# A step's key page load ahead of its value page load, and bias rows spread over four steps

## The chip, the core and the metric

The kernel runs on one core of a Trainium2 chip. The metric is device time in microseconds (us), the median of several runs. The engines are TensorE (PE; its weight loads are shown apart as PEld), VectorE (DVE), ScalarE (ACT), GpSimd (POOL) and SyncE (SP), which here does nothing but issue DMAs in the order of its own queue. An engine executes its instructions in order; engines and DMAs meet at semaphores.

## What is computed

One inference step of a two-layer decoder: a pooling mixer, then a "forgetting attention" layer. A prompt of 1024 tokens attends to itself, and 8 samples with 4 new tokens each attend to 2048 past rows of a paged cache plus their own new rows. The part that the change touches is the second attention, in the reference:

```python
def gather_pages(cache, page_table):
    g = cache[page_table]
    return g.reshape((g.shape[0], g.shape[1] * g.shape[2]) + g.shape[3:])

def forget_attend(q, q_idx, k, v, fk, fq):
    s = jnp.einsum('bqhd,bkhd->bhqk', q, k, preferred_element_type=jnp.float32) * (HEAD_DIM ** -0.5)
    s = s + (jnp.transpose(fq, (0, 2, 1))[..., :, None] - jnp.transpose(fk, (0, 2, 1))[..., None, :])
    mask = jnp.arange(k.shape[1])[None, :] <= q_idx[:, None]
    s = jnp.where(mask, s, NEG)
    p = jax.nn.softmax(s, axis=-1)
    return jnp.einsum('bhqk,bkhd->bqhd', p.astype(v.dtype), v)
```

There are 16 heads of 64 and 16 pages of 128 rows for each sample, all in float32. A page is 128 x 1024 elements, 512 KB, for keys and as much for values; 128 pages of each are read.

## The kernel before

A front stage (about two thirds of the time) does the first layer and the projections. Then `stage_attention` runs prompt and sample attention side by side in one list of steps, `STEPS` = 151. In step s PE transposes key page s (`turn_K`, L1966), multiplies the probabilities of page s - 22 with its values (`page_values`, L2005; `V0` = 22), and does a quarter of a prompt round: transposing probabilities (L1923), scores (L1913), values (L1940), norms (L1953). After every fourth page it scores four pages at once (`page_scores`, L1984), and DVE adds the forget bias to them (`page_rows`, L2258). Samples take 16 steps each (`UN`), and a pair of prompt heads takes 16 too; so the work repeats with a period of 16 steps. Steps 0 to 127 turn pages; the value products go on to step 149. After that the output product follows (L2066).

Key pages lie in a ring of `KR` = 3 buffers, value pages in one of `VR` = 4. All loads are issued by SP in one fixed order, made by sorting a list `loads` of (time in steps, what, index). Each load waits on SP for its buffer: a key load for the transposes of the page that was in it (`s_Kt`), a value load for the value products of the page four back (`s_pv`), a bias row group for DVE (`s_rowe`). What stands behind a waiting load in the list waits with it. Before "K" and "V" loads SP reads the page number from the page table (`TENSOR_LOAD` and `ISA` at L1747, L1748).

In the list, the key load for page t has the time t - 2.7 and the value load for page t the time t + 17.6. So in step n the queue has the value load of page n - 18 (time n - 0.4), then prompt loads if any (q, k, nF, Vt, z: 512 KB each, six in 16 steps), then in every fourth step the bias rows of a group j (time 4j - 4.9; four DMAs at L1761, one for each quarter of the heads, 32 KB each as read), then the key load of page n + 3 (time n + 0.3). Near the end seven loads of output weights (L1781) and two of stored rows (L1767) go in between.

Of the kernel before, what the change touches and what calls it, by code (L numbers as in the profile page):

```python
# [31 lines left out]
NT = 4  # L32
# [14 lines left out]
NH = 16  # L47
# [5 lines left out]
NR = NH * NT  # L53
# [7 lines left out]
VR = 4  # L61
QUAD = 32
# [3 lines left out]
def rows_of(i):  # L66

    return P if i < QB else NS
# [44 lines left out]
def build(nc, x_prompt, x_sample, state_pool, cache_k, cache_v, cache_logf, page_table, c_prompt,  # L113
# [26 lines left out]
    def sem(name):  # L140
        stage_sems.append(nc.alloc_semaphore(name))
        return stage_sems[-1]
# [13 lines left out]
    def scratch(name, shape):  # L156
        return nc.dram_tensor(name, shape, F32, kind="Internal").ap()
# [10 lines left out]
    G_d = scratch("G_d", (NB * NH, PAST + NS))  # L168
# [44 lines left out]
    B = early.take("B", [P, 2, PAST + NS])  # L213
# [1315 lines left out]
    def stage_attention():  # L1529
# [4 lines left out]
        HG, QUAD = 4, 32  # L1534
        GC = D // HG
        KG = 4
# [34 lines left out]
        V = Arena(V_at).take("V", [P, VR, D])  # L1571
# [41 lines left out]
        V0 = UN + 6  # L1613
# [54 lines left out]
        s_qst, s_B = sem("s_qst"), [sem(f"s_B{i}") for i in range(4)]  # L1668
# [21 lines left out]
        def page_was(t):  # L1690

            return t % KR if t < AHEAD + KR else t - KR
# [3 lines left out]
        loads = []  # L1696
        for t in range(PAGES):
            if t >= AHEAD:
                loads.append((page_was(t) + 0.3, "K", t))
            loads.append((t + V0 - VR - 0.4, "V", t))  # L1700
        for p in range(NP):
            for n, what in enumerate(("q", "k", "nF0", "nF1", "Vt", "z")):
                if p == 0 and what != "z":
                    continue
                loads.append((PL + UN * p - 20 + 2 * n, what, p))
        for j in range(NGR, PAGES // KG):
            loads.append((KG * j - 4.9, "B", j))
        loads.append((9.5, "set", 0))
        for k, at in enumerate((129.3, 132.3, 134.3, 136.3, 138.3, 140.3, 142.3)):
            loads.append((at, "W", k))  # L1710
# [4 lines left out]
        with nc.Block() as block:  # L1715
            @block.sync
            def _(sp):
                def query_load(p, what):
                    i = p % 2
                    if p >= 2:  # L1720
                        sp.wait_ge(s_S, 12 * (p - 1))
                    src, dst = (qT_d, qT) if what == "q" else (kT_d, kT)
                    sp.dma_start(dst[:, i], src[p, :, 0:SEQ]).then_inc(s_qk[i], 16)

                def forget_load(p, h):
                    i = p % 2
                    if p >= 2:
                        sp.wait_ge(s_bias, 24 * (p - 1))
                    sp.dma_start(nF[:, i, h], negF_d[2 * p + h:2 * p + h + 1, :].broadcast_to([P, SEQ])).then_inc(
                        s_nF[i], 16)  # L1730

                def gate_load(p):
                    i = p % 2
                    if p >= 2:
                        sp.wait_ge(s_gate, 4 * (p - 1))
                    sp.dma_start(zT[:, i], zT_d[p, :, 0:SEQ]).then_inc(s_z[i], 16)

                def value_load(p):
                    i = p % 2
                    if p >= 2:  # L1740
                        sp.wait_ge(s_O, 12 * (p - 1))
                    sp.dma_start(Vt[:, i], vp[:, :, p * P:(p + 1) * P]).then_inc(s_Vt[i], 16)

                reg = sp.alloc_register("page5")

                def page(t):
                    sp.reg_load(reg, pt[0:1, t:t + 1])  # L1747
                    return bass.ds(sp.snap(reg, min_val=0, max_val=n_phys - 1), 1)  # L1748

                def bias_load(j):  # L1750

                    bq, g = j // NGR, j % NGR
                    if bq == 1:
                        sp.wait_ge(s_ones, 1)
                    sp.wait_ge(s_rowe, j - NGR + 1)
                    if g == NGR - 1 and bq >= 2:
                        sp.wait_ge(s_side_read, sides_before[UN * (bq - 1)] + 1)
                    n0, n1 = KG * g * P, PAST + NS if g == NGR - 1 else KG * (g + 1) * P
                    for q in range(HG):
                        at = bq * NH + q * NH // HG  # L1760
                        sp.dma_start(B[q * QUAD:q * QUAD + NR // HG, bq % 2, n0:n1],  # L1761
                                     G_d[at:at + NH // HG, n0:n1].unsqueeze(1).broadcast_to([NH // HG, NT, n1 - n0])).then_inc(
                            s_B[j % 4], 16)

                def gated_load(k):
                    sp.wait_ge(s_ogd[k % 2], 16 * (k // 2 + 1))
                    sp.dma_start(og_in[k][:, :], og_d[k, :, 0:SEQ]).then_inc(s_ogin[k], 16)  # L1767

                for _, what, t in loads:
                    if what in ("q", "k"):  # L1770
                        query_load(t, what)
                    elif what in ("nF0", "nF1"):
                        forget_load(t, int(what[-1]))
                    elif what == "z":
                        gate_load(t)
                    elif what == "set":
                        sp.dma_start(z_s[:, :, :], zT_d[:, :, SEQ:T].rearrange("k p n -> p k n")).then_inc(s_set, 16)
                        sp.dma_start(v_s[:, :], vs).then_inc(s_set, 16)
                    elif what == "W":
                        sp.wait_ge(s_sc, PAGES // KG)  # L1780
                        sp.dma_start(raw[t][:, :], b_out_w[0][t * P:(t + 1) * P, :]).then_inc(s_raw[t], 16)  # L1781
                    elif what == "O":
                        sp.wait_ge(s_sc, PAGES // KG)
                        gated_load(t)
                    elif what == "Vt":
                        value_load(t)
                    elif what == "B":
                        bias_load(t)
                    elif what == "K":
                        sp.wait_ge(s_Kt, page_was(t) + 1)  # L1790
                        sp.dma_start(K[:, t % KR], k_rows[page(t)].rearrange("a k n -> (a k) n")).then_inc(
                            s_K[t % KR], 16)
                    else:
                        if t >= VR:
                            sp.wait_ge(s_pv, t - VR + 1)
                        else:
                            sp.wait_ge(s_Kt, KR + t + 1)
                        sp.dma_start(V[:, t % VR], v_rows[page(t)].rearrange("a k n -> (a k) n")).then_inc(
                            s_V[t % VR], 16)

                sp.wait_ge(s_pv, PAGES)
                for k in range(EARLY, STORED):
                    gated_load(k)
                sp.wait_ge(s_first_hi, 1)
                sp.wait_ge(s_first_lo, 1)
                sp.dma_start(raw[7][:, :], b_out_w[0][7 * P:8 * P, :]).then_inc(s_raw[7], 16)
                sp.dma_start(postg[:, :], post_g[1:2, :].broadcast_to([P, D])).then_inc(s_g, 16)
                sp.wait_ge(s_low, KD - EARLY)
                sp.dma_start(G[:, 0, :], gate_d[1, 0:1, :].broadcast_to([P, D])).then_inc(s_g, 16)
                for b in range(NB):  # L1810
                    sp.dma_start(G[b * NT:(b + 1) * NT, 1, :], gate_d[1, 1 + b:2 + b, :].broadcast_to([NT, D])).then_inc(s_gs, 16)
                for m in range(3):
                    sp.dma_start(x_in[m][:, :], x1_d[ORDER[m]]).then_inc(s_x[m], 16)
                for m, t in enumerate(ORDER):
                    r = rows_of(t)
                    sp.wait_ge(s_new, m + 1)
                    sp.dma_start(yp[:, t, :] if t < QB else ys, x_in[m % 3][0:r, :]).then_inc(s_store[m % 3], 16)
                    if m + 3 < TT:
                        u = ORDER[m + 3]
                        sp.wait_ge(s_store[m % 3], 16 * (m // 3 + 1))  # L1820
                        sp.dma_start(x_in[m % 3][0:rows_of(u), :], x1_d[u, 0:rows_of(u)]).then_inc(s_x[m % 3], 16)
                for i in range(3):
                    sp.wait_ge(s_store[i], 16 * 3)
# [538 lines left out]
    stage_front()  # L2362
    end_stage()
    stage_attention()
    ctx.close()

# [26 lines left out]
```

## Time and profile before

| what | us |
|---|---|
| median of 3 runs | 1879.55 (1878.88 to 1881.53) |
| profiled execution, its own time | 1880.92 |
| span of that profile | 1879.2 |
| PE busy over the span | 1764.7 (94%) |
| DVE, ACT, POOL busy | 832.7, 511.7, 625.9 |
| attention stage, first key page to last value page | 1218 to 1776 |

"Span" is the time from the first to the last instruction in the profile; times inside a trace are counted from its start. A busy engine is no proof that it is the limit, and idle time of an engine that nothing waits for costs nothing: what counts is which wait ends last. In the rows further down, a number after an instruction in square brackets is the idle time of its engine just before it and what ended it; "issue" there means that the profile saw nothing that ended it. SP does no work of its own; for it the duration shown is that of issuing a DMA, and the time to landing is a view of its own.

### The profile page before, as it was taken

To read this page: it belongs to the slowest core of one execution; us is meant where nothing else is said; L and a number is where in the kernel's file an instruction comes from. 1 tells how busy PE (TensorE), PEld (TensorE's weight loads), DVE (VectorE), ACT (ScalarE), POOL (GpSimd) and SP (SyncE) were. 2 spreads that over 40 slices of the span, in tenths; PEclk is the share of its full clock that TensorE was granted. 3 is DMA by queue.
4 is the path that set the end of the run, shared out by engine and by line. 5 is a ranking of instruction groups with operands and counts; after the bars stand their busy time and mean duration, and the time that the engine had idled before them with its cause. 6 is when DMAs were issued, how large, how long until landed. Compare 5 with 4: busy or idle time off the path is not lost. (4 is left out here: it accounts for less than half of the span.)

```text
span 1879.2 us, 34414 instructions
## 1 busy us (share of the span) xinstructions
PE 1764.7 (94%) x13824; PEld 1466.9 (78%) x13824; DVE 832.7 (44%) x1210; ACT 511.7 (27%) x985; POOL 625.9 (33%) x526
## 2 busy tenths in 40 slices
PE   5999999999999999889999999889999999999898
PEld 1999999999987776679999999846666666665586
DVE  2731613506435568642011001066666667666453
ACT  3310110101121222320000010145555555555411
POOL 2423223223348878522222223232122111112530
PEclk9999999999999999989999999999999999999999
DMA  9223323242166544325432345278888988987742
GB/s 342 89 78 119 95 96 103 84 146 77 39 214 218 187 136 146 108 74 133 119 95 72 106 156 165 82 253 307 312 308 317 320 312 315 317 309 256 272 127 75
DMA packets 202169, 332.66 MB, mean 177 GB/s; under 512 B 34977, under 2 KB 135994, under 8 KB 199651
## 3 DMA queue, kind: packets, MB, share of 16 engines
q1 hardware_dynamic: 172147, 288.24, 46.5%
q10 hardware_dynamic: 29864, 42.22, 6.4%
q8 instruction: 111, 1.82, 0.4%
q14 instruction: 47, 0.39, 0.1%
HBM read 285.95 MB, written 44.45 MB: 176 GB/s over the span
## 5 line engine op out<-in xcount | busy, mean ns | idle before, releaser
L100 PE MATMUL ps<-actH,w_hi_a 128*128 128x352 f32 x1656 | 362.7, 327 | 0.0
L86 POOL CAST w_hi_a<-w_raw_a 128x1024 fp32r<-128x1024 f32 (+1 forms) x129 | 137.4, 1065 | 674.9 <-PE ps L100 560.7
L100 PE MATMUL ps<-actH,w_lo_a 128*128 128x352 f32 x1656 | 357.4, 323 | 0.0
L100 PE MATMUL ps<-actL,w_hi_a 128*128 128x352 f32 x1656 | 357.0, 324 | 0.0
L88 POOL TENSOR_TENSOR w_lo_a<-w_raw_a,w_hi_a 128x1024 fp32r<-128x1024 f32 (+1 forms) x129 | 315.1, 2443 | 10.4
L100 PEld LDWEIGHTS ps<-actH,w_hi_a 128*128 128x128 f32 x1656 | 280.5, 189 | 13.6 <-issue 13.4
L100 PEld LDWEIGHTS ps<-actH,w_lo_a 128*128 128x128 f32 x1656 | 284.6, 188 | 0.0
L100 PEld LDWEIGHTS ps<-actL,w_hi_a 128*128 128x128 f32 x1656 | 281.9, 188 | 0.0
L2282 DVE COPY KT<-ps 128x512 f32<-128x512 f32 x128 | 88.3, 691 | 202.2 <-PE ps L1966 201.9
L1858 POOL TENSOR_SCALAR diag<-ident,rinv 128x128 f32<-128x128 f32 x128 | 75.8, 603 | 257.7 <-DVE rinv L2232 257.7
L1966 PE MATMUL ps<-ident,K 128*128 128x128 f32 x992 | 133.0, 279 | 29.6 <-issue 15.6
L1966 PEld LDWEIGHTS ps<-ident,K 128*128 128x128 f32 x992 | 111.7, 143 | 45.3 <-issue 37.0
L2133 ACT COPY PT<-ps 128x512 f32<-128x512 f32 (+2 forms) x192 | 92.5, 482 | 175.0 <-PE ps L1923 173.7
L2220 DVE SCALAR_TENSOR_TENSOR Sb<-nF,Ftok,ps 128x512 f32<-128x512 f32 (+2 forms) x192 | 109.3, 611 | 50.6 <-PE ps L1913 50.5
L1423 DVE SCALAR_TENSOR_TENSOR g<-ps,chan,sz 128x1056 f32<-128x1056 f32 x16 | 21.1, 1318 | 201.3 <-PE ps L100 201.3
L1059 PE MATMUL ps<-w_hi_a,actH 128*128 128x512 f32 (+1 forms) x288 | 93.7, 406 | 16.3 <-POOL w_lo_a L88 16.2
L1923 PE MATMUL ps<-ident,Sb 128*128 128x128 f32 x576 | 101.0, 284 | 7.1 <-ACT PT L2133 7.1
L1923 PEld LDWEIGHTS ps<-ident,Sb 128*128 128x128 f32 x576 | 63.2, 140 | 51.3 <-issue 46.4
L394 DVE COPY tk<-ps 128x512 f32<-128x512 f32 (+1 forms) x48 | 23.7, 547 | 174.6 <-PE ps L384 174.6
L2125 ACT ACTIVATE Sb<-Sb,nmax 128x128 f32<-128x128 f32 (+7 forms) x128 | 99.3, 777 | 0.9 <-DVE nmax L2227 0.3
L2143 ACT COPY KT<-ps 128x512 f32<-128x512 f32 x128 | 75.3, 588 | 78.0 <-PE ps L1966 77.3
L1059 PE MATMUL ps<-w_hi_a,actL 128*128 128x512 f32 (+1 forms) x288 | 90.5, 395 | 0.0
(248 smaller groups left out, 2299.2 us busy)
## 6 DMA issues: line engine op xcount, KB each, us to landing
V<-in_cache_v_dram SPq DMA_DIRECT2D x128, 512.0 KB, 5.4
K<-in_cache_k_dram SPq DMA_DIRECT2D x124, 512.0 KB, 6.2
w_raw_a<-in_a_out_w_dram SPq DMA_DIRECT2D x48, 512.0 KB, 3.6
ada<-in_ada_w_dram SPq DMA_DIRECT2D x16, 1024.0 KB, 7.1
w_raw_a<-in_a_in_w_dram SPq DMA_DIRECT2D x32, 512.0 KB, 5.9
g_d<-g ACTq DMA_DIRECT2D x16, 528.0 KB, 2.7
mov_t<-g_d SPq DMA_DIRECT2D x16, 528.0 KB, 4.7
ada<-in_ada_w_dram SPq DMA_DIRECT2D x16, 512.0 KB, 4.9
```

The source lines that it names most:

```text
L86: pool.tensor_copy(high, raw).then_inc(w["hi_ready"], 1)
L88: pool.tensor_tensor(low, raw, high.bitcast(F32), ALU.subtract).then_inc(w["split"], 1)
L100: mm = pe.matmul(acc[:, c, 0:CH], wt[:, j % SPL, k, :], act[:, k0 + k, c * CH:(c + 1) * CH], start=first and k == 0 and s == 0, stop=last ...
L1059: mm = pe.matmul(ps[0:rows_of(t), 2 * (n % 4) + c, :], act[:, k, at], wt[:, c * BANK:(c + 1) * BANK], start=k == 0 and s == 0, stop=k == n ...
L1858: pool.tensor_scalar(diag[:, R % 2, u, h, :], ident[:, :], rinv[:, R % 2, u, h:h + 1], None, ALU.mult).then_inc(s_diag, 1)
L1923: mm = pe.transpose(ps[:, 2, j * P:(j + 1) * P], Sb[:, R % 2, h, at + j * P:at + (j + 1) * P], ident[:, :])
L1966: mm = pe.transpose(ps[:, page_bank(t) + c // 4, c % 4 * P:(c % 4 + 1) * P], page[:, c * P:(c + 1) * P], ident[:, :])
L2125: act.activation(t, t, ACT.Exp, bias=nmax[:, R % 2, u, h:h + 1], accum_out=rsum[:, R % 2, u, h:h + 1]).then_inc(s_exp, 1)
L2133: act.copy(PT[:, n % 2, h, 0:w * P], ps[:, 2, 0:w * P]).then_inc(s_PTe, 1)
L2143: act.copy(KT[:, s // KG % 2, 0:4, s % KG * P:(s % KG + 1) * P], ps[:, page_bank(s), :].rearrange("p (c n) -> p c n", c=4)).then_inc(s_Ka, 1)
L2220: dve.scalar_tensor_tensor(out=Sb[:, R % 2, h, at:at + w * P], in0=nF[:, p % 2, h, b0 * P:(b0 + w) * P], scalar=Ftok[:, i, 2 * p + h:2 * p ...
L2282: dve.tensor_copy(KT[:, s // KG % 2, 4:8, s % KG * P:(s % KG + 1) * P], ps[:, page_bank(s) + 1, :].rearrange("p (c n) -> p c n", c=4)).the ...
```

## The change

The value load of page t gets the time t + 18.4 in place of t + 17.6, so it stands behind the key load of the same step (time n + 0.4 against n + 0.3). The four bias rows of a group become four entries of the list, a step apart, at 4j - 5.5, 4j - 4.5, 4j - 3.5 and 4j - 2.5, each with the waits that the group had. Nothing else is edited; PE, DVE, ACT and POOL have the instructions that they had, in the same order.

```diff
-            loads.append((t + V0 - VR - 0.4, "V", t))
+            loads.append((t + V0 - VR + 0.4, "V", t))
...
-            loads.append((KG * j - 4.9, "B", j))
+            for q in range(HG):
+                loads.append((KG * j - 5.5 + q, f"B{q}", j))
...
-                def bias_load(j):
+                def bias_load(j, q):
...
-                    for q in range(HG):
-                        at = bq * NH + q * NH // HG
-                        sp.dma_start(B[q * QUAD:q * QUAD + NR // HG, bq % 2, n0:n1],
-                                     G_d[at:at + NH // HG, n0:n1].unsqueeze(1).broadcast_to([NH // HG, NT, n1 - n0])).then_inc(
-                            s_B[j % 4], 16)
+                    at = bq * NH + q * NH // HG
+                    sp.dma_start(B[q * QUAD:q * QUAD + NR // HG, bq % 2, n0:n1],
+                                 G_d[at:at + NH // HG, n0:n1].unsqueeze(1).broadcast_to([NH // HG, NT, n1 - n0])).then_inc(
+                        s_B[j % 4], 16)
...
-                    elif what == "B":
-                        bias_load(t)
+                    elif what[0] == "B":
+                        bias_load(t, int(what[-1]))
```

SP's queue before, from the value load of page 29 to that of page 30, in the middle of the stage (V and K are the page loads, B the bias rows, pt the page table):

```order
L1798 DMA V<-in_cache_v_dram 128x1024
L1761 DMA B<-G_d 16x1x512 x4
L1747 TENSOR_LOAD pt
L1748 ISA
L1791 DMA K<-in_cache_k_dram 128x1024
L1747 TENSOR_LOAD pt
L1748 ISA
L1798 DMA V<-in_cache_v_dram 128x1024
L1723 DMA qT<-qT_d 128x1024
L1747 TENSOR_LOAD pt
L1748 ISA
L1791 DMA K<-in_cache_k_dram 128x1024
```

The same place after, from the bias row ahead of the key load of page 50 (the first K above) to the key load of page 51 (the second):

```order
L1761 DMA B<-G_d 16x1x512
L1748 TENSOR_LOAD pt
L1749 ISA
L1791 DMA K<-in_cache_k_dram 128x1024
L1748 TENSOR_LOAD pt
L1749 ISA
L1798 DMA V<-in_cache_v_dram 128x1024
L1761 DMA B<-G_d 16x1x512
L1724 DMA qT<-qT_d 128x1024
L1748 TENSOR_LOAD pt
L1749 ISA
L1791 DMA K<-in_cache_k_dram 128x1024
```

The key load of page 50 stood behind value page 29 and four bias rows and now stands ahead of that value load; one bias row goes with each value load.

SP's queue near the end of the stage before, from the value load of page 110 on (raw_l is the first block of output weights):

```order
L1798 DMA V<-in_cache_v_dram 128x1024
L1747 TENSOR_LOAD pt
L1748 ISA
L1798 DMA V<-in_cache_v_dram 128x1024
L1781 DMA raw_l_11493<-in_b_out_w_dram 128x1024
```

And after, from the same value load:

```order
L1798 DMA V<-in_cache_v_dram 128x1024
L1781 DMA raw_l_11493<-in_b_out_w_dram 128x1024
L1748 TENSOR_LOAD pt
L1749 ISA
L1798 DMA V<-in_cache_v_dram 128x1024
```

The weight load went in behind value page 111 and now goes in behind page 110.

## Rows read from the trace of the kernel before

**Rows 1.** The page: busy us (share of the span) by engine.

```profile
PE 1764.7 (94%) x13824; PEld 1466.9 (78%) x13824; DVE 832.7 (44%) x1210; ACT 511.7 (27%) x985; POOL 625.9 (33%) x526
```

**Rows 2.** Busy us by stretch: length, PE, PEld, DVE, ACT, POOL, clock, DMA share, GB/s.

```profile
1276.00:1715.00 439.00, 418.74 (x5420) 274.16 (x5422) 290.36 (x524) 242.79 (x524) 81.57 (x156) 1.00 0.88 312
...
1382.50:1384.50 2.00, 2.00 (x21) 0.91 (x12) 1.90 (x4) 0.08 (x1) 0.53 (x1) 1.00 0.26 71
...
1386.50:1390.50 4.00, 4.00 (x65) 2.67 (x53) 2.67 (x6) 2.83 (x7) 0.41 (x1) 1.00 0.91 328
1390.50:1395.00 4.50, 3.30 (x42) 2.05 (x36) 2.45 (x5) 3.79 (x9) 0.00 (x0) 1.00 1.00 379
```

**Rows 3.** All waits of PE, 1276 to 1715: us in total, times, longest.

```profile
PE ps L1966 <- issue: 15.6, 18, 2.5
PE ps L2022 <- ACT KT L2143: 2.8, 6, 0.5
PE ps L2029 <- ACT KT L2143: 1.7, 7, 0.2
```

**Rows 4.** Timeline of SP's DMA issues, 1379 to 1386: start, us of issuing.

```profile
1379.34 0.33 SPq L1798 DMA_DIRECT2D V<-in_cache_v_dram  x1
1379.73 2.64 SPq L1761 DMA_DIRECT2D B<-G_d  x4
1383.37 0.34 SPq L1791 DMA_DIRECT2D K<-in_cache_k_dram  x1
...
1385.49 0.33 SPq L1791 DMA_DIRECT2D K<-in_cache_k_dram  x1
```

**Rows 5.** Time to landing of one issue, the key load of 1385.49.

```profile
DMA to landing us min/median/max: 6.9/6.9/6.9
```

**Rows 6.** Timeline of PE, 1376 to 1395, some rows: start, us, idle before.

```profile
1376.17 1.04 PE L1966 MATMUL ps<-ident,K 128*128 128x128 f32 x8
...
1378.19 0.64 PE L2005 MATMUL ps<-V,PTd 128*32 128x256 f32 x8
...
1379.85 1.09 PE L1966 MATMUL ps<-ident,K 128*128 128x128 f32 x8
...
1392.52 1.06 PE L1966 MATMUL ps<-ident,K 128*128 128x128 f32 x8 [1.20 <-issue]
...
1394.36 0.64 PE L2005 MATMUL ps<-V,PTd 128*32 128x256 f32 x8
```

**Rows 7.** SP's own waits, 1276 to 1715: us in total, times, longest.

```profile
SPq L1747 <- PE ps L2005: 161.5, 79, 4.0
SPq L1747 <- PE ps L1966: 1.8, 7, 0.3
```

**Rows 8.** Timeline of PE, transposes of key pages 26, 90, 93, 106 and 122.

```profile
1288.68 1.04 PE L1966 MATMUL ps<-ident,K 128*128 128x128 f32 x8
...
1559.02 1.04 PE L1966 MATMUL ps<-ident,K 128*128 128x128 f32 x8
...
1570.43 1.06 PE L1966 MATMUL ps<-ident,K 128*128 128x128 f32 x8 [0.43 <-issue]
...
1624.42 1.04 PE L1966 MATMUL ps<-ident,K 128*128 128x128 f32 x8
...
1692.51 1.04 PE L1966 MATMUL ps<-ident,K 128*128 128x128 f32 x8
```

**Rows 9.** Landing of key loads (L1791), then value loads (L1798), 1276 to 1715.

```profile
DMA to landing us min/median/max: 3.4/6.5/10.3
...
DMA to landing us min/median/max: 3.5/5.7/8.3
```

**Rows 10.** Idle of PE before L1966, 1560.5 to 1625.4: us, times.

```profile
  issue: 0.7, 2
```

**Rows 11.** Timeline of SP, then of PE, in the ramp, 1237 to 1247.

```profile
1237.84 2.68 SPq L1761 DMA_DIRECT2D B<-G_d  x4
...
1245.84 1.09 PE L1966 MATMUL ps<-ident,K 128*128 128x128 f32 x8 [1.02 <-DMA K<-in_cache_k_dram]
```

## The prediction

> **What bounds the kernel now.** I read the page first, then the stretch that the change touches, then the waits in it. The page shows a kernel that lives on TensorE: 94% busy over the span [rows 1]. The two edited lists act in the attention stage alone. There I took the part from 1276 to 1715 us, in which every step turns one key page, scores it, adds one value page into the sample rows and does a quarter of a prompt round. In these 439.0 us PE is busy for 418.7 at full granted clock, the DMA engines for 0.88 at 312 GB/s; DVE has 290 us of work, ScalarE 243, POOL 82 [rows 2]. So PE sets the pace, and what can be gained is its idle time: 439.0 - 418.7 = 20.3 us.
>
> The waits of PE in that stretch say what the idle time is: 15.6 us in 18 pauses stand before L1966, the transposes of a key page, under the name "issue"; the other 4.5 us belong to the sample's side work [rows 3]. "Issue" means that the profile found no releaser, so I looked for it. The key load that SP issues at 1385.49 takes 6.9 us to land [rows 4, 5], at 1392.4; PE, idle for 1.20 us, begins to turn a page at 1392.52 [rows 6]. I compared the landing of each page with the start of its transposes in the same way: all 18 pauses end about 0.1 us behind a landing. PE waits for key pages.
>
> Two things make the page late, and the queue of SP shows both. SP's own waits in the stretch are 161.5 us for L2005 (the value products, which set a value slot free) and 1.8 us for L1966 (which sets a key slot free) [rows 7]: it nearly always stands at a value load, with a key load behind it whose slot has been free for some time. And at every fourth step four bias rows, 2.64 us of issuing [rows 4], go in between. Look at 1379: PE has turned a page by 1376.17 + 1.04 = 1377.2, so the next load into that slot could go out 0.5 us later (SP needs as much from the end of L2005 at 1378.19 + 0.64 = 1378.8 to the value load at 1379.34), at 1377.7. It goes out at 1383.37: after the value load, and after 2.64 us of bias rows [rows 4, 6]. The next key page could go out at 1379.85 + 1.09 + 0.5 = 1381.4 and goes at 1385.49, 4.0 us late. Meanwhile the DMA engines have little to do (share 0.26 from 1382.5 to 1384.5), and then too much at once (1.00 from 1390.5 to 1395) [rows 2].
>
> **The swap of key and value loads.** PE works in the order: turn page n, value products of page n-22, turn page n+1. SP's new order is the order in which the slots come free, so a key load waits for its transposes at the head of the queue, and the value load behind it needs a later event anyway: 1377.2 against 1378.8 in the example. The added wait at the head therefore delays nobody. The page of the pause above would go out at 1381.4 instead of 1385.49 and, with the same 6.9 us, land at 1388.3; PE wants it at 1392.52 - 1.20 = 1391.3. Is that so for all? A key load goes out three steps ahead of its use. The shortest three steps that I found run from 1559.02 to 1570.43 - 0.43 = 1570.00 [rows 8]; less the transposes and SP's half microsecond 10.98 - 1.04 - 0.5 = 9.4 us remain to land. The loads take 3.4, 6.5 and 10.3 us (least, median, longest) [rows 9], the longest among them in the crowds that the present order makes. So nearly all pauses go.
>
> What is the removal worth? By the idle time, 15.6 us. By whole periods (16 steps): the same transposes start at 1288.68, 1559.02, 1624.42 and 1692.51 [rows 8]. From first to last are 6 periods of (1692.51 - 1288.68) / 6 = 67.3 us; the one from 1559.02 to 1624.42 took 65.4 us and had only 0.7 us of pauses [rows 10], so 64.7 without any. This also shows that other engines keep that pace for a whole period: no slower wait stands behind the pauses. The stretch of 104 steps is 6.5 periods: 6.5 x (67.3 - 64.7) = **16.9 us**. I take this larger value, since modelled ends of matmuls cover a little of each pause. Against it I set **2 us** of waits that stay: the same bytes in less time raise the DMA share from 0.88 to 0.88 x 439 / 422 = 0.92, and then a load behind a run of extra loads is now and then late. Its ends are 0 and half the pauses (8.5 us, the second rival).
>
> The value loads are pushed behind a key load. One page more ahead of them costs 512 KB at 379 GB/s = 1.4 us. The value load of 1379.34 [rows 4] is used at 1394.36 [rows 6], 15.0 us later, and no value load of the stretch took more than 8.3 us to land [rows 9]: 6.7 us of cover at the least. No L2005 in the stretch is among the PE waits [rows 3]. Cost nothing; without that cover, 1.4 us a step.
>
> **The bias rows.** The issues are as many as before, 2.64 / 4 = 0.66 us a step in place of 2.64 us in one. The first goes half a step sooner, the last some two and a half steps later than now; the group is added by DVE seven steps after its last row, nearly 30 us, so DVE waits for none. What the spreading brings in the steady stretch is already in the 16.9 us, as the pauses end only once. In the ramp it has a place of its own: the group issued from 1237.84 (2.68 us) holds the key load behind it, and PE idles 1.02 us for that page, until 1245.84 [rows 11]. One row in place of four lets it out 2 us sooner; but the load ahead of it may still be in the way, and a later wait of the ramp can swallow what is won. Between 0 and 1.0 us, I take **0.6 us**, nearer the upper end since the load is ahead by twice the pause.
>
> **Loads at the end.** The first weight load (L1781) of the output product and those after it now go in one value load earlier. The weights come sooner, which nobody waits for. A value load now stands behind one weight load more, but it has to wait for the products of its own step first, as the weight load does not: nothing; without that cover, 1.4 us for each of nine such loads at most.
>
> **What a rule of the chip would say against it.** The row of 1390.5 to 1395 shows 379 GB/s over 4.5 us with the DMA engines full [rows 2]; the stretch without pauses needs 312 x 439 / 422 = 325 GB/s, 86% of that. The Trainium skill (DMA: Bandwidth & Descriptors, Specifications) gives a core some 358 GB/s from HBM; the trace goes above it for those 4.5 us. By that figure the need would be an estimated 91%, the queue would seldom run dry, and more of the pauses would stay, as in the second rival; by the row it is the forecast.
>
> **The sum.** 16.9 - 2 + 0.6 = 15.5 us. The profiled execution took 1880.92 us by its own time (span 1879.2), so 1865.4; it lies 1.37 us above the median of the runs, 1879.55, which gives **1864.0 us**.
>
> **The rivals.** (a) *The forecast*, 1860.5 to 1868: gains of 11.5 to 19. Chance 0.66. (b) *The DMA engines are the limit*: at 0.92 of their time a crowd in the short steps pushes key pages past their 9.4 us, whatever the order of issue. For it: the landings up to 10.3 us, and a share of 0.91 at only 328 GB/s just ahead of 1390.5 [rows 2]. Against it: the 2 us at 0.26 while a free slot stood unfilled. Half of the pauses stay: 1879.55 - 8.5 = 1871. Chance 0.20. (c) *It does not do what it says*: the pauses would be PE's own issue time and the landings a coincidence, or the loads land just as late from another cause; no gain, 1879.5. Against it: 18 pauses that each end on a landing. Chance 0.08. (d) *Slower: value pages become the late ones.* Each step now puts a key load, a bias row and at times a prompt load ahead of the value load. It decides from the point where the 15.0 us between issue and use (1379.34 to 1394.36) no longer do, that is where landings go from at most 8.3 us [rows 9] up to 15; 0.2 us a step in 104 steps would be 21 us, less the 15.5 gained: 1885. Against it: the bytes are the same and the longest landing uses little over half. Chance 0.06.
>
> **How the numbers follow.** The likeliest is (a), 1864.0. Its own range holds 0.66; going up to 1872 takes in most of (b), so 1860 to 1872 leaves out some 0.2. A measurement of this kernel tells apart about 0.2% (3.8 us). (a) and (b) are faster: 0.86; (c) is the same: 0.08; (d) slower: 0.06.
>
> **What would show it.** In the profile after: PE's idle time before L1966 in the stretch falls from 15.6 us to under 4; SP's waits turn, with both L1966 and L2005 named in about equal numbers; key loads go out half a microsecond behind their transposes; the period is near 64.7 us; the DMA share rises to about 0.92 and the value products still wait for nothing. If the period stays above 66 with key pages landing just before their use, (b) is right. If DVE waits for bias rows, or PE before L2005, I have misjudged a cover.

## The result and the profile after

The changed kernel takes 1862.07 us (median of 4 runs, 1861.13 to 1862.49), against 1879.22 us for the kernel before beside it; the ratio is 0.9894, with a 95% interval of 0.9873 to 0.9916. That is 17.2 us by the medians. The profiled execution took 1862.49 us (span 1860.8), 18.4 us under the one before. The forecast was 15.5 us less and 1864.0 us.

Where the time went is read from the same views. PE's waits in the steady stretch of the changed kernel, 1277 to 1695 us, in total, times and longest, against [rows 3]:

```profile
PE ps L2022 <- ACT KT L2143: 2.7, 6, 0.5
PE ps L2029 <- ACT KT L2143: 1.7, 7, 0.2
```

The row of 15.6 us before L1966 is gone, all 18 pauses of it. The two waits of the sample's side work stand as they were. Busy time by stretch (length, PE, PEld, DVE, ACT, POOL, clock, DMA share, GB/s), against the first of [rows 2]:

```profile
1277.00:1695.00 418.00, 413.60 (x5401) 273.32 (x5402) 289.16 (x522) 239.70 (x520) 81.45 (x156) 1.00 0.93 325
```

PE is idle for 4.4 us of 418.0; much the same bytes move at 325 GB/s with a DMA share of 0.93. Two transposes six periods apart (key pages 26 and 122), against the first and the last of [rows 8]:

```profile
1288.95 1.04 PE L1966 MATMUL ps<-ident,K 128*128 128x128 f32 x8
...
1675.67 1.04 PE L1966 MATMUL ps<-ident,K 128*128 128x128 f32 x8
```

They are 386.72 us apart, 64.45 us a period, where they were 403.83, or 67.3 a period. So 17.1 us of the 18.4 lie in these 96 steps alone.

SP's timeline at the place of [rows 4], from the value load of page 28 to the key load of page 51, and under it PE's (start, us):

```profile
1371.78 0.33 SPq L1798 DMA_DIRECT2D V<-in_cache_v_dram  x1
1372.16 0.68 SPq L1761 DMA_DIRECT2D B<-G_d  x1
1373.81 0.34 SPq L1791 DMA_DIRECT2D K<-in_cache_k_dram  x1
1375.19 0.33 SPq L1798 DMA_DIRECT2D V<-in_cache_v_dram  x1
1375.57 0.68 SPq L1761 DMA_DIRECT2D B<-G_d  x1
1376.30 0.39 SPq L1724 DMA_DIRECT2D qT<-qT_d  x1
1377.45 0.33 SPq L1791 DMA_DIRECT2D K<-in_cache_k_dram  x1
```

```profile
1372.02 1.04 PE L1966 MATMUL ps<-ident,K 128*128 128x128 f32 x8
1374.04 0.64 PE L2005 MATMUL ps<-V,PTd 128*32 128x256 f32 x8
1375.71 1.09 PE L1966 MATMUL ps<-ident,K 128*128 128x128 f32 x8
...
1387.00 1.04 PE L1966 MATMUL ps<-ident,K 128*128 128x128 f32 x8
```

The transposes of page 47 end at 1372.02 + 1.04 = 1373.06 and the key load into that buffer goes out 0.75 us later; it was 6.2 us. For the next page it is 1377.45 - 1376.80 = 0.65 us, where it was 4.6. Page 51, for which PE idled 1.20 us in [rows 6], is now turned at 1387.00 with no idle time before it. SP's own waits, against [rows 7], then the landings of key and of value loads, against [rows 9]:

```profile
SPq L1748 <- PE ps L2005: 74.4, 78, 4.3
SPq L1748 <- PE ps L1966: 54.3, 72, 1.8
SPq L1761 <- DVE Sd L2258: 5.9, 12, 0.7
```

```profile
DMA to landing us min/median/max: 3.7/5.4/8.2
...
DMA to landing us min/median/max: 3.5/5.3/7.0
```

SP now waits for each kind of page buffer about as often, and a key load goes out soon after its own buffer is free: from the end of the transposes that free it to the issue, over pages 24 to 127, the median was 4.30 us before (longest 7.05) and is 0.66 (longest 1.67). The third row is new: a bias row, issued earlier than its group was, sometimes has to wait for DVE, 0.7 us at most, and no wait of PE came of it. Landings have become shorter too: the median of the key loads fell from 6.5 to 5.4 us, the longest from 10.3 to 8.2. Value loads, pushed behind a key load, are at 5.3 where they were 5.7.

### The profile page after: what moved, and what is told of

Read it like the earlier page. It is cut to its first block and busy times, and to the rows that moved or that the text cites. A ratio compares the mean times of both kernels' runs of the same rounds, so it can differ in the third digit from the quotient of the medians.

```text
span 1860.8 us, 34444 instructions
## 1 busy us (share of the span) xinstructions
PE 1760.6 (95%) x13824; PEld 1467.3 (79%) x13824; DVE 834.3 (45%) x1210; ACT 510.1 (27%) x985; POOL 625.1 (34%) x526
## 5 line engine op out<-in xcount | busy, mean ns | idle before, releaser
L88 POOL TENSOR_TENSOR w_lo_a<-w_raw_a,w_hi_a 128x1024 fp32r<-128x1024 f32 (+1 forms) x129 | 315.0, 2442 | 10.3
L1966 PE MATMUL ps<-ident,K 128*128 128x128 f32 x992 | 132.7, 278 | 14.9 <-PEq L154 5.6
L1966 PEld LDWEIGHTS ps<-ident,K 128*128 128x128 f32 x992 | 112.5, 143 | 27.2 <-issue 17.2
L1059 PE MATMUL ps<-w_lo_a,actH 128*128 128x512 f32 (+1 forms) x288 | 90.2, 394 | 0.0
```

Source lines behind the costliest of these rows:

```text
L88: pool.tensor_tensor(low, raw, high.bitcast(F32), ALU.subtract).then_inc(w["split"], 1)
L1059: mm = pe.matmul(ps[0:rows_of(t), 2 * (n % 4) + c, :], act[:, k, at], wt[:, c * BANK:(c + 1) * BANK], start=k == 0 and s == 0, stop=k == n ...
L1966: mm = pe.transpose(ps[:, page_bank(t) + c // 4, c % 4 * P:(c % 4 + 1) * P], page[:, c * P:(c + 1) * P], ident[:, :])
```

## The experiments

Two theories of what made the key pages late were open, since the edit has two halves: A, a value load that waits at the head of SP's queue; B, the group of four bias rows. A third, C, was the rival of the prediction that the DMA engines themselves are the limit. All medians below stand beside runs of the kernel before on the same chip (1880.89 us beside the first three runs and the attempt at the ramp, 1881.43 beside the others).

**The changed kernel again**, for the comparisons.

> The changed kernel once more, beside the others on the same chip. Every theory: 17 to 18 us below the kernel before (1860.5 to 1863), no idle time of PE before the key page transposes between 1276 and 1695 us.

Measured: 1862.68 us, ratio 0.9901 (0.9882 to 0.9919), and the same 64.45 us a period.

**The swap alone.**

```diff
-            loads.append((t + V0 - VR - 0.4, "V", t))
+            loads.append((t + V0 - VR + 0.4, "V", t))
```

> The kernel before with the value load's time alone changed (t + 18.4); the bias rows stay a group of four ahead of the key load. Theory A (the key load is late because it stands behind a value load that waits): SP has the 2.64 us of bias rows done while it would wait for the transposes anyway, or is late by 2 us at most, and a landing of 5 to 7 us still fits in 9.4 us: 1861 to 1865, idle of PE before L1966 in the steady stretch under 2 us. Theory B (the group of four bias rows is what makes it late, and then the crowd): 10 us or more of the pauses stay, 1870 to 1877.

Measured: 1863.26 us, ratio 0.9908 (0.9889 to 0.9927). No row of PE before L1966 is left between 1277 and 1697. SP's waits there:

```profile
SPq L1747 <- PE ps L2005: 74.3, 57, 4.2
SPq L1747 <- PE ps L1966: 68.8, 52, 2.4
```

As theory A has it. With the group of four still in place the period is 64.46 us, worked out from the ends of the transposes of pages 26 and 122 as before. The swap is enough for all that the steady stretch has to give.

**The bias rows alone.** The changed kernel with one line put back:

```diff
-            loads.append((t + V0 - VR + 0.4, "V", t))
+            loads.append((t + V0 - VR - 0.4, "V", t))
```

> The changed kernel with the value load back at t + 17.6: only the bias rows are spread. Theory A: key loads stay 1 to 3.3 us late behind the value loads; about half of the pauses stay, 1868 to 1875, and SP still waits nearly always for L2005. Theory B: nearly all pauses go, 1862 to 1865.

Measured: 1867.39 us, ratio 0.9930 (0.9912 to 0.9948). That is under the range of theory A and above that of theory B. PE's wait before L1966, SP's waits, and the landing of key loads, 1277 to 1697, three views:

```profile
PE ps L1966 <- issue: 4.5, 7, 0.9
```

```profile
SPq L1748 <- PE ps L2005: 124.3, 87, 3.5
SPq L1748 <- PE ps L1966: 1.8, 7, 0.4
```

```profile
DMA to landing us min/median/max: 4.2/6.2/9.3
```

SP still stands at value loads nearly always, and yet 15.6 us of pauses have become 4.5. So neither theory holds alone. A key page is late when the delay of its issue and its landing together pass what three steps leave. The delay has a median of 4.30 us before, 3.46 here and 0.57 with the swap alone; landings have a median of 6.5 us before, 6.2 here and 6.0 with the swap alone. Taking either half away brings most pages under the limit. The swap brings all of them there, and the spreading the greater part; the two gains do not add up (17.6 us for the swap, 13.5 for the spreading, 18.2 for both, by the medians).

**Key loads a step later.** The changed kernel, with less time for the landing and nothing else:

```diff
+        def LATE(t):
+            return 1 if t >= V0 else 0
...
-                loads.append((page_was(t) + 0.3, "K", t))
+                loads.append((page_was(t) + LATE(t) + 0.3, "K", t))
...
-                        sp.wait_ge(s_Kt, page_was(t) + 1)
+                        sp.wait_ge(s_Kt, page_was(t) + LATE(t) + 1)
```

> The changed kernel with every key load from page 22 on issued a step later: it waits for the transposes of the page after the one that set its buffer free. What is left for the landing falls from three steps to two, by the period of the changed kernel 5.1 to 7.9 us in place of 9 to 12, against landings of 3.7, 5.4 and 8.2 us (least, median, longest). Theory A (PE waits exactly for issue + landing): pauses come back in the short steps, in a quarter of all steps or more, 10 to 25 us in sum: 1870 to 1888. Theory C (the DMA engines' crowd makes the pauses, not the time of issue): within 3 us of the changed kernel, 1860 to 1866.

Measured: 1878.1 us, ratio 0.9981 (0.9968 to 0.9994). The transposes are on line 1970 in this kernel. PE's longest wait and the landing of key loads, 1277 to 1697:

```profile
PE ps L1970 <- issue: 13.5, 18, 2.0
```

```profile
DMA to landing us min/median/max: 3.5/5.2/7.7
```

The pauses are back, nearly as many as before, while the loads land as fast as in the changed kernel and bias rows are spread. The delay of issue is back too, with a median of 4.84 us, and each pause, here and in the kernel before, ends 0.09 us behind the landing of its page. So PE waits for issue plus landing, and the time of issue by itself makes or removes the pauses; theory C does not give this.

**Value loads a step later.**

```diff
-            loads.append((t + V0 - VR + 0.4, "V", t))
+            loads.append((t + V0 - VR + 1.4 if t >= VR else t + V0 - VR + 0.4, "V", t))
...
-                            sp.wait_ge(s_pv, t - VR + 1)
+                            sp.wait_ge(s_pv, t - VR + 2)
```

> The changed kernel with every value load from page 4 on issued a step later (it waits for one more page's value products). Its cover falls from 15 us between issue and use to about 11, against landings of at most 7 to 8 us. Theory A: nothing changes, 1861 to 1864, and no wait of PE before L2005. The slower rival (value pages are near their limit): waits before L2005 and 5 us or more on top, 1867 or above.

Measured: 1863.57 us, ratio 0.9906 (0.9871 to 0.9940), no wait of PE before L2005 between 1277 and 1697, and a period of 64.45 us. A whole step more of delay for the value pages costs nothing there, so the cover that the prediction claimed for them is there, and the slower rival is far off. Near the end of the stage, where loads of weights go in as well, it is not quite enough, and theory A did not expect that:

```profile
1758.39 0.64 PE L2005 MATMUL ps<-V,PTd 128*32 128x256 f32 x8 [0.98 <-DMA V<-in_cache_v_dram]
```

From page 127 to the end of the span this run takes 166.8 us, the changed kernel 165.5.

**More bytes.** A needless copy of a cache page (512 KB) to a scratch tensor, in every eighth step and then in every fourth:

```diff
+        for j in range(8, PAGES // 8 * 8 - 8, 8):
+            if j >= V0:
+                loads.append((j + 0.35, "X", j))
...
+                    elif what == "X":
+                        n_X[0] += 16
+                        sp.dma_start(X_d[t], k_rows[t:t + 1].rearrange("a k n -> (a k) n")).then_inc(s_X, 16)
```

> The changed kernel with a needless transfer of 512 KB (a cache page to a scratch tensor in HBM) between key and value load of every eighth step, 12 in all. Theory A (the DMA engines still have room: share 0.93, 323 GB/s): about 340 GB/s and a share near 0.97, pauses of 3 us at most in sum, 1861 to 1865. Theory C (the DMA engines are the limit after the change): each transfer lengthens the stage by its own 1.4 us, 17 us, about 1879.

> The same in every fourth step, 25 transfers in all. Theory A: some 356 GB/s would be asked for, a share of 1.0, so the room is used up and key pages come late: 3 to 15 us on top of the changed kernel, 1865 to 1877. Theory C: 25 times 1.4 us, 35 us, about 1897.

Measured: 1863.33 us with 12 copies, ratio 0.9897 (0.9864 to 0.9930), and 1861.95 us with 25, ratio 0.9894 (0.9861 to 0.9927). The stretch 1277 to 1695 with 25 copies, and the landing of its key loads:

```profile
1277.00:1695.00 418.00, 413.57 (x5401) 273.06 (x5400) 288.81 (x522) 239.70 (x519) 81.46 (x156) 1.00 0.97 356
```

```profile
DMA to landing us min/median/max: 4.0/6.2/8.4
```

356 GB/s for 418 us and not one pause before a key page. Theory C expected 17 and 35 us and falls. Theory A missed the second run too: it put 3 to 15 us on it, because it took a share near 1.0 for used-up room. The landings lengthened to a median of 6.2 us, and a longest of 8.4 still fits: no key page landed less than 1.6 us before PE began to turn it (1.8 us in the changed kernel).

**An attempt at the ramp.** Three loads of the list moved ahead of the first key load:

```diff
-                loads.append((PL + UN * p - 20 + 2 * n, what, p))
+                loads.append((PL + UN * p - 20 + 2 * n if p else -1.0, what, p))
...
-        loads.append((9.5, "set", 0))
+        loads.append((-2.0, "set", 0))
```

> The changed kernel with the three loads of times 9.5 and 10.0 (two small sample loads and the first gate tile) moved to the head of the list, before the first key load. In the ramp PE idles 4.3 us in four waits for key pages 11, 12, 13 and 16, and page 13 stands behind these three loads. If the order of SP is the cause there too, the waits for pages 13 and 16 shrink: 1860 to 1861.5, 1 to 2 us below the changed kernel. If the ramp is bound by the landing time of three pages in flight, or a later wait swallows it: the same as the changed kernel within 0.5 us.

Measured: 1861.59 us, ratio 0.9898 (0.9880 to 0.9917), beside 1862.68 for the changed kernel. That is not to be told from no change, as the intervals overlap. PE's timeline in its ramp:

```profile
1237.04 1.09 PE L1966 MATMUL ps<-ident,K 128*128 128x128 f32 x8 [0.83 <-DMA K<-in_cache_k_dram]
1239.54 1.92 PE L1966 MATMUL ps<-ident,K 128*128 128x128 f32 x8 [1.41 <-DMA K<-in_cache_k_dram]
...
1246.01 1.06 PE L1966 MATMUL ps<-ident,K 128*128 128x128 f32 x8 [0.88 <-DVE KT L2282]
...
1255.26 0.98 PE L1966 MATMUL ps<-ident,K 128*128 128x128 f32 x7 [1.12 <-DVE Sd L2269]
```

The waits for pages 13 and 16 are gone, as hoped, but the way from page 9 to page 23 takes 41.5 us, against 41.7 and 41.1 in the two traces of the changed kernel: two pages are still waited for, and the waits for DVE behind them take up the rest. No run here beats the changed kernel by more than can be measured.

## Why the prediction came out as it did

- **What bounds the kernel** held: PE sets the pace, its waits named "issue" before L1966 were waits for key pages, and no other engine's wait stood behind them. All 18 are gone, and the six periods from page 26 to page 122 are alike within 0.02 us.
- **Worth of the removal: the first step that failed.** The term of 16.9 us was too small. By the turning of pages 24 to 127 the stretch went from 437.0 to 418.3 us, 18.7 less. The step that was off is the period without pauses: I took 64.7 us, from a period of 65.4 with 0.7 us of PE idle time. It is 64.45, so the two pauses of that period had cost 0.95. The idle row of PE leaves out the part that lies under the modelled ends of the matmuls before; I had named this and then used the row for the subtraction all the same. 6.5 times 0.25 us makes 1.6 of the 1.8 missing. The weight loads in front of the same transposes show what PE's row of 15.6 us left out. Their idle time in the steady stretch, before and after, fell by 19.1 us:

```profile
PEld ps L1966 <- issue: 24.3, 41, 2.7
...
PEld ps L1966 <- issue: 5.2, 26, 0.2
```

- **The 2 us of waits that stay: the second step that failed.** They were 0. I charged them for a DMA share of 0.92. The share came (0.93), the waits did not: the landings got shorter, with a longest of 8.2 us against the 9.4 that I had worked out as room, and they stayed within it even at 0.97. The higher share was spread more evenly: of 192 slices of 2 us from page 26 on, 26 had a DMA share under 0.7 before and one after. That this is what shortened the landings is not shown: the swap alone left a median of 6.0 and a longest of 8.9 us, the spreading alone 6.2 and 9.3.
- **Value loads behind key loads** at no cost: held, in the steady stretch with a step to spare.
- **Bias rows.** DVE has no wait for them, PE gains nothing from them in the steady stretch beyond the swap: as said. In the ramp 0.6 us was predicted. From page 9 to page 23 the kernel before took 42.2 us, the changed one 41.7 and 41.1, the two runs with extra copies, which begin behind page 23, 43.5 and 42.3, and the swap alone 42.9. Kernels that are the same up to there differ by 2.4 us, so the 0.6 is neither shown nor refuted. What I did not see is that the spreading alone would have brought 11 of the 15.6 us of pauses; the text told them as two causes of one delay, and only the runs show how they overlap.
- **Loads at the end** at nothing: from page 127 to the end of the span it is 165.4 us before and 165.5 after.
- **The rule of the chip.** The Trainium skill (DMA: Bandwidth & Descriptors, Specifications) gives a core about 358 GB/s from HBM. Over 418 us the run with 25 copies moved 356, the greatest rate here over a long stretch; for 4.5 us the trace before had 379 [rows 2]. The copies make some 31 of the 356 (25 times 512 KB in 418 us) and are written to HBM as well as read from it, which the rate counts once, so no run here shows the figure as a limit. What I drew from it, that at nine tenths of that rate pauses would stay, is contradicted.
- **A term that the sum did not have.** From page 0 to page 9 the kernel before took 15.2 us and the changed one 16.8. Busy time by stretch for the first 6 us of these pages, before and then after:

```profile
1218.20:1224.20 6.00, 6.00 (x37) 5.65 (x38) 2.80 (x6) 2.94 (x6) 5.92 (x5) 0.71 0.44 100
...
1217.33:1223.33 6.00, 6.00 (x29) 6.00 (x30) 2.96 (x5) 2.35 (x5) 5.92 (x5) 0.52 0.37 96
```

PE had been idle for 5.6 us just before, and its granted clock (the last figure but two) had fallen to the lower of its two levels, 1.2 of 2.4 GHz; after the change it stayed there longer, 0.52 over these 6 us against 0.71. All eight traces with the swap have 16.8 us here, and the two without it, the kernel before and the bias rows alone, 15.2. Yet no load that the change moves goes out before page 9, so why the two go together stays open.
- **The whole.** 18.7 us in the stretch, 0.5 in the ramp and 0.9 by which the first key page came sooner, less the 1.6 of the first nine pages, make the 18.4 us between the two profiled executions, to rounding. The forecast of 15.5 had the right places and sign. Its two terms named above were 3.8 us short together; that the medians lie only 1.7 us beyond it is in part luck, as the 1.6 that I had not foreseen go the other way. The time of 1862.07 us lies near the lower end of the range of 1860 to 1872; taken against the kernel before beside it, the ratio of 0.9894 is just under the 0.9896 that 1860 makes of 1879.55.

## What to carry to other kernels

Issue loads in the order in which their buffers come free: in a queue that runs in order, a load that waits holds up every later one, however long their buffers have been free. Count for each ring the delay of the issue plus the landing against the steps that it has; below that limit more delay cost nothing here, and above it the engine stopped for the page, 18 times in 104 steps. To see whether the transfers or the queue are at fault, add transfers that nobody needs: if the time stays, the bytes are not the limit of the kernel that you added them to.

## What the runs showed that I had not expected

The DMA engines carried 356 GB/s at a share of 0.97 for 418 us, and the key loads still landed within 8.4 us; a share of 0.88 with loads in bunches had them at 10.3. Here a high share was no sign of lateness by itself. And issuing counts: four bias rows of 32 KB held SP for 2.64 us [rows 4], about the time in which the DMA engines move a megabyte at 379 GB/s, and spreading them removed 11 us of pauses although the same bytes moved in as many issues.
